# Attention phase of a two-layer encoder: key norm factors computed in all 512 columns, and a third w_o unit beside the last head pair

**Trace summary.** The page is one execution under the profiler, slowest core; times in us unless marked ns, Lnnn a source line. Parts: engine busy times, 40 slices in busy tenths (PEclk is TensorE's granted clock), DMA queues, the critical chain, the costliest instruction groups (busy, mean ns, idle before and its releaser), DMA issues.

```text
span 1858.1 us, 26529 instructions
## 1 busy us (share of the span) xinstructions
PE 1848.1 (99%) x10116; PEld 1581.6 (85%) x10116; DVE 1310.8 (71%) x2086; ACT 819.9 (44%) x1344; POOL 292.3 (16%) x247
## 2 busy tenths in 40 slices
PE   9999999999999999999999999999999999999999
PEld 7898988977688988989889898898777788989889
DVE  7686865975466867768767686686776666868666
ACT  5343443643244433435534343465655543433333
POOL 0210401203301203102021130111111002104011
PEclk9999999999999999999999999999999999999999
DMA  5244236632032222348323223662222232332356
GB/s 186 75 142 119 91 114 173 166 127 91 23 114 102 102 97 86 114 123 229 102 74 131 91 91 114 181 156 86 70 80 79 74 114 74 113 110 90 111 159 162
DMA packets 79737, 210.70 MB, mean 113 GB/s; under 512 B 15144, under 2 KB 28105, under 8 KB 79626
## 3 DMA queue, kind: packets, MB, share of 16 engines
q1 hardware_dynamic: 56800, 182.48, 28.6%
q0 software_dynamic: 9216, 16.78, 5.3%
q10 hardware_dynamic: 13610, 9.93, 1.9%
HBM read 190.29 MB, written 3.93 MB: 105 GB/s over the span
## 4 chain that ended last, share of the span: by engine, by line
PE 98%; DVE 1%; ACT 0%; DMA 0%; issue 0%; SPq 0%; ACTq 0%; DVEq 0%
PE bank L1290 25%; PE bank L1292 25%; PE bank L1291 25%; PE bank L1242 6%; PE bank L1245 5%; PE bank L1246 5%; PE bank L1402 1%; PE bank L1569 1%; PE bank L1553 1%; PE bank L1415 1%; PE bank L1393 1%; PE bank L1423 0%; PE bank L1541 0%; PE bank L1382 0%; DMA x<-in_x_tokens 0%; PE bank L1345 0%
## 5 line engine op out<-in xcount | busy, mean ns | idle before, releaser
L1290 PE MATMUL bank<-xh,whr 128*128 128x512 f32 x1408 | 551.5, 392 | 2.3 <-DVE wlr L466 1.0
L1291 PE MATMUL bank<-xl,whr 128*128 128x512 f32 x1408 | 549.1, 390 | 0.0
L1292 PE MATMUL bank<-xh,wlr 128*128 128x512 f32 x1408 | 549.0, 390 | 0.0
L457 ACT ACTIVATE whr<-rest 128x512 fp32r<-128x512 f32 (+1 forms) x445 | 273.2, 616 | 455.4 <-PE bank L1292 445.5
L466 DVE TENSOR_TENSOR wlr<-rest,whr 128x512 fp32r<-128x512 f32 (+1 forms) x445 | 323.3, 730 | 124.5 <-ACT whr L457 121.7
L1290 PE MATMUL bank<-hsh,whr 128*128 128x256 f32 x1232 | 349.1, 283 | 0.4 <-issue 0.3
L1291 PE MATMUL bank<-hsl,whr 128*128 128x256 f32 x1232 | 348.6, 283 | 0.0
L1292 PE MATMUL bank<-hsh,wlr 128*128 128x256 f32 x1232 | 348.6, 283 | 0.0
L1290 PEld LDWEIGHTS bank<-xh,whr 128*128 128x128 f32 x1408 | 265.1, 188 | 60.0 <-issue 2.1
L1292 PEld LDWEIGHTS bank<-xh,wlr 128*128 128x128 f32 x1408 | 265.0, 188 | 55.7
L1291 PEld LDWEIGHTS bank<-xl,whr 128*128 128x128 f32 x1408 | 265.1, 188 | 55.4 <-issue 1.0
(11 more groups left out here) (188 smaller groups left out, 2114.6 us busy)
## 6 DMA issues: line engine op xcount, KB each, us to landing
rest<-in_ffn_w_up SPq DMA_DIRECT2D x62, 512.0 KB, 4.7
rest<-in_ffn_w_gate SPq DMA_DIRECT2D x61, 512.0 KB, 3.8
rest<-in_ffn_w_down SPq DMA_DIRECT2D x54, 512.0 KB, 4.6
raw_area<-in_ffn_w_gate SPq DMA_DIRECT2D x26, 512.0 KB, 3.7
raw_area<-in_ffn_w_up SPq DMA_DIRECT2D x26, 512.0 KB, 4.7
raw_area<-in_ffn_w_down SPq DMA_DIRECT2D x26, 512.0 KB, 4.6
raw_area<-in_w_qkv SPq DMA_DIRECT2D x24, 512.0 KB, 3.4
rest<-rest POOLq DMA_DIRECT2D x38, 256.0 KB, 4.6
```

The source lines that it names most:

```text
L457: act.activation(whr[:, at:at + st.kb, :].rearrange("p k c -> p (k c)"), weights(st, buf)[:, 0, :], ACT.Copy).then_inc(high, 1)
L1290: pe.matmul(out, whr[:, at, :], hi, start=start, stop=False, skip_group_check=onto)
L1291: pe.matmul(out, whr[:, at, :], lo, start=False, stop=False, skip_group_check=onto)
L1292: return pe.matmul(out, wlr[:, at, :], hi, start=False, stop=stop, skip_group_check=onto)
```

**Old kernel.**

| what | before |
| --- | --- |
| median of three runs | 1862.9 us |
| the profiled execution: its time, its span | 1859.85 us, 1858.1 us |
| TensorE matmul busy | 1848.1 us (99%) |
| VectorE busy, ScalarE busy | 1310.8 us (71%), 819.9 us (44%) |
| TensorE / VectorE / ScalarE busy from 1200 to 1400 us (attention) | 200.0 / 146.2 / 116.0 us |
| one pair of heads, from one value transpose to the next (1370.35 to 1396.60 us in the chain) | 26.25 us |
| the only idle time of TensorE that the waits show from 1180 to 1520 us | 2.0 us at 1460 us, in the w_o units beside the last pair, for ScalarE |
| ScalarE, one pass over 128x512 (squares of the keys) | 0.63 us |
| VectorE, reciprocal of 128x2 | 0.16 us |
| granted TensorE clock | full in the whole span |

**Computes.**

```python
def rmsnorm(x, g):
    y = x * lax.rsqrt(jnp.mean(x * x, axis=-1, keepdims=True) + EPS)
    return y * g

def na_mixer(xn, w_qkv, gq, gk, rpb, w_o):
    qkv = (xn @ w_qkv).reshape(B, L, 3, N_HEADS, HEAD_DIM)     # 16 heads of 64
    q, k, v = rmsnorm(qkv[:, :, 0], gq), rmsnorm(qkv[:, :, 1], gk), qkv[:, :, 2]
    ...
        sc = einsum(q_r, k_blk) * scale + bias                  # masked to 16 columns
        p = softmax(sc)
        out = einsum(p, v_blk)
    return out @ w_o
```

**Change tried.** The keys' mean of squares is one matmul of a 128x128 block matrix (1/64 within a head, zero elsewhere; set by four small fills) with the squared keys, so that the mean comes out in every column. ScalarE takes the square root of all 128x512, VectorE the reciprocal of all 128x512, and the keys are multiplied by it. `key_factor` and the widening copy go. The queries' means keep the old form, four small products, now in a hook of their own. In VectorE's order the queries' small reciprocal stands between the keys' product and the moving out of the values. Beside the last pair a third w_o unit is worked on, its weights are split before the last scores are used, and the hooks are spread over three units.

```diff
+                if attends and not projects:
+                    split_high(act, by["w_o"], 0, 2)
...
                 if projects:
-                    act.wait_ge(ms_mm, p + 1)
-                    act.activation(rqk[:, :, :, :], bank[3][:, 0:4 * TT].rearrange("p (a t h) -> p a t h", a=2, t=TT),
-                                   ACT.Sqrt, bias=cst[:, C_EPS:C_EPS + 1]).then_inc(ms_std, 1)
+                    act.wait_ge(k_mean, p + 1)
+                    act.activation(rk[:, :], bank[3][:, :], ACT.Sqrt, bias=cst[:, C_EPS:C_EPS + 1]).then_inc(k_std, 1)
                     if attends:
                         act.wait_ge(s_mm, 4 * p)
                     act.activation(qh[:, :], qt[:, :], ACT.Copy).then_inc(qh_done, 1)
+                    act.wait_ge(q_mean, p + 1)
+                    act.activation(rq[:, :, :], bank[3][:, 0:2 * TT].rearrange("p (t h) -> p t h", t=TT), ACT.Sqrt,
+                                   bias=cst[:, C_EPS:C_EPS + 1]).then_inc(q_std, 1)
                     act.wait_ge(kn_done, p + 1)
...
                 if projects:
-                    dve.wait_ge(ms_std, p + 1)
-                    dve.reciprocal(rqk[:, :, :, :], rqk[:, :, :, :]).then_inc(rqk_done, 1)
-                    dve.wait_ge(rqk_done, p + 1)
-                    dve.tensor_copy(kwide[:, :, :].rearrange("p t (h c) -> p t h c", h=2),
-                                    rqk[:, 1, :, :].unsqueeze(3).to_broadcast([P, TT, 2, HD])).then_inc(kw_done, 1)
-                    dve.wait_ge(kb_mm, p + 1)
-
-                    dve.scalar_tensor_tensor(out=kt[:, :], in0=kt[:, :], scalar=gqk[:, 0:1], in1=bank[3][:, :],
+                    dve.wait_ge(k_std, p + 1)
+                    dve.reciprocal(rk[:, :], rk[:, :]).then_inc(rk_done, 1)
+                    dve.wait_ge(rk_done, p + 1)
+                    dve.scalar_tensor_tensor(out=kt[:, :], in0=kt[:, :], scalar=gqk[:, 0:1], in1=rk[:, :],
                                              op0=ALU.mult, op1=ALU.mult).then_inc(kn_done, 1)
+                    dve.wait_ge(q_std, p + 1)
+                    dve.reciprocal(rq[:, :, :], rq[:, :, :]).then_inc(rq_done, 1)
                     if attends:
                         dve.wait_ge(v_mm, p)
                     scaled(ph, p, 2, vt[:, :], unit_bank(ph, p, 2))
...
-                def squares_mean():
-                    pe.wait_ge(sqq_done, p + 1)
+                def key_mean():
                     pe.wait_ge(sqk_done, p + 1)
+                    pe.wait_ge(heads_done, 4)
                     if attends:
                         pe.wait_ge(vs_done, p)
-                    for a_, sq in enumerate((sqq, sqk)):
-                        for t in range(TT):
-                            at = a_ * 2 * TT + 2 * t
-                            last = pe.matmul(bank[3][:, at:at + 2], sq[:, t * P:(t + 1) * P], cst[:, C_HEAD:C_HEAD + 2],
-                                             start=True, stop=True)
-                    last.then_inc(ms_mm, 1)
-
-                def key_factor(pair=p):
-
-                    pe.wait_ge(kw_done, pair + 1)
+                    pe.matmul(bank[3][:, :], heads[:, :], sqk[:, :], start=True, stop=True).then_inc(k_mean, 1)
+
+                def query_mean():
+                    pe.wait_ge(sqq_done, p + 1)
+                    pe.wait_ge(k_std, p + 1)
                     for t in range(TT):
-                        last = pe.matmul(bank[3][:, t * P:(t + 1) * P], kwide[:, t, :], ident, start=True, stop=True)
-                    last.then_inc(kb_mm, 1)
+                        last = pe.matmul(bank[3][:, 2 * t:2 * t + 2], sqq[:, t * P:(t + 1) * P],
+                                         cst[:, C_HEAD:C_HEAD + 2], start=True, stop=True)
+                    last.then_inc(q_mean, 1)
...
-                    unit(ph, 0, 0, waits=parts, ks=ks, hooks={1: leftovers, 2: first_scores, 6: lambda: scores(1)})
+                    unit(ph, 0, 0, waits=parts, ks=ks, hooks={1: leftovers, 2: first_scores})
                     pe.wait_ge(evac, ph.group0 - 1 + EVAC_CREDIT)
-                    unit(ph, 0, 1, ks=ks, hooks={0: lambda: (turn(0), turn(1)), 3: first_values,
-                                                 4: lambda: (turn(2), turn(3)), 5: lambda: second_values(p - 1)})
+                    unit(ph, 0, 1, ks=ks, hooks={1: lambda: scores(1), 4: lambda: (turn(0), turn(1))})
+                    pe.wait_ge(vs_done, PAIRS)
+                    unit(ph, 0, 2, ks=range(6), hooks={0: first_values, 2: lambda: (turn(2), turn(3)),
+                                                               4: lambda: second_values(p - 1)})
                     for j in range(2):
                         unit(ph, 0, j, waits=parts, ks=[KD - 1])
+                    unit(ph, 0, 2, waits=parts, ks=range(6, KD))
                     return
...
-                unit(ph, p, 2, hooks={1: second_scores, 4: first_values, 5: squares_mean, 7: key_factor})
+                unit(ph, p, 2, hooks={1: second_scores, 4: first_values, 5: key_mean, 7: query_mean})
                 turn(2)
                 turn(3)
```

More of the change, by code:

```diff
@@ L237, in build_trunk @@
         ident = cst[:, C_ID:C_ID + P]
+        heads = small[:, 5 * P:6 * P]
         def region(rows):
@@ L275, in build_trunk @@
         own.close()
-        (wh2, wl2, qt, kt, vt, sqq, sqk, vs, qh, ql, kh, kl, braw, bmask, sc, pt, oh, ol, rsum, nmax, rqk,
-         kwide) = region([
+        (wh2, wl2, qt, kt, vt, sqq, sqk, vs, qh, ql, kh, kl, braw, bmask, sc, pt, oh, ol, rsum, nmax, rq,
+         rk) = region([
             ("wh2", [P, KD, P], F32R), ("wl2", [P, KD, P], F32R), ("qt", [P, TOK]), ("kt", [P, TOK]), ("vt", [P, TOK]),
@@ L282, in build_trunk @@
             ("oh", [P, KD, TOK], F32R), ("ol", [P, KD, TOK], F32R), ("rsum", [P, 2, 2]), ("nmax", [P, 2, 2]),
-            ("rqk", [P, 2, TT, 2]), ("kwide", [P, TT, P])])
+            ("rq", [P, TT, 2]), ("rk", [P, TOK])])
         wh, wl = wh + [wh2], wl + [wl2]
@@ L317, in build_trunk @@
         t_mm, t_done, oh_done, ol_done = sem("t_mm"), sem("t_done"), sem("oh_done"), sem("ol_done")
[L318 to L321, removed]
+        sqq_done, sqk_done, heads_done = sem("sqq_done"), sem("sqk_done"), sem("heads_done")
+        q_mean, q_std, rq_done, k_mean, k_std, rk_done = (sem("q_mean"), sem("q_std"), sem("rq_done"), sem("k_mean"),
+                                                          sem("k_std"), sem("rk_done"))
+        kn_done, v_mm, vs_done = sem("kn_done"), sem("v_mm"), sem("vs_done")
         qh_done, ql_done, kh_done, kl_done = sem("qh_done"), sem("ql_done"), sem("kh_done"), sem("kl_done")
@@ L334, in unit_bank @@
                 return (0, 1, 2 if isinstance(i, int) and i == 0 else 0)[j]
+            if ph.name == "w_o" and isinstance(i, int) and i == 0:
+                return (0, 1, 3, 2)[j]
             return j
@@ L722, in attention @@
                 elif attends:
+                    probs_t(0)
+                    probs_t(1)
                     exps(2)
                     exps(3)
-                    probs_t(0)
-                    probs_t(1)
-                    split_high(act, by["w_o"], 0, 2)
                 if projects:
-                    act.wait_ge(ms_mm, p + 1)
-                    act.activation(rqk[:, :, :, :], bank[3][:, 0:4 * TT].rearrange("p (a t h) -> p a t h", a=2, t=TT),
-                                   ACT.Sqrt, bias=cst[:, C_EPS:C_EPS + 1]).then_inc(ms_std, 1)
+                    act.wait_ge(k_mean, p + 1)
+                    act.activation(rk[:, :], bank[3][:, :], ACT.Sqrt, bias=cst[:, C_EPS:C_EPS + 1]).then_inc(k_std, 1)
                     if attends:
@@ L758, in body @@
                             split_high(act, *ahead(ph, i, j, last))
-                        if ph.name in NORM_OF and isinstance(i, int) and i == 0 and j < 2:
+                        if ph.name == "w_o" and isinstance(i, int) and i == 0 and j < 2:
+                            if j == 1:
+                                evacuate(ph, i, 0)
+                                evacuate(ph, i, 1)
+                        elif ph.name in NORM_OF and isinstance(i, int) and i == 0 and j < 2:
                             if j == 0:
@@ L1093, in maxima @@
                         dve.scalar_tensor_tensor(out=sc[:, h, t, :], in0=bank[4 + h % 2][:, t * SEQ:(t + 1) * SEQ],
-                                                 scalar=rqk[:, 0, 2 * s + t, a_:a_ + 1],
+                                                 scalar=rq[:, 2 * s + t, a_:a_ + 1],
                                                  in1=bmask[:, a_, (2 - 2 * t) * GRID_W:(6 - 2 * t) * GRID_W],
@@ L1115, in attention @@
                     if not attends:
+                        dve.wait_ge(f_mm, 1)
+                        for h in range(2):
+                            for g in range(2):
+                                dve.memset(heads[h * HD:(h + 1) * HD, g * HD:(g + 1) * HD], 1.0 / HD if g == h else 0.0)\
+                                   .then_inc(heads_done, 1)
```

(49 more changed lines are left out.)

**Forecast.** The prediction took TensorE to bound the attention phase, with VectorE's late move of the values holding the next unit. Its sum was 7 x 1.55 - 0.9 - 2.0 = +8 us, so 1871 us, range 1865 to 1877 us.

**Outcome.** New time over old: 1.0073, so slower.

The changed kernel took 1876.8 us (median of six runs, 1870.62 to 1879.79) beside 1862.42 us for the kernel before (median of six): a ratio of 1.0073, 95% interval 1.006 to 1.0086, or about 13.6 us slower. The forecast was 1871 us, with a range of 1865 to 1877 us. The profiled execution took 1876.29 us, with a span of 1874.5 us.

What follows compares the result with a forecast made beforehand.

Steps and rivals of the forecast that it cites:

- the 3.35 us reciprocal on VectorE: Keys' factors on VectorE: 128x512 reciprocal takes 3.35 us, delaying the values' move and the next pair's query unit.
- The stall of a pair: Query unit after pairs 1 to 7: starts 1.55 us later than before; new TensorE stall of about 2.5 us.
- The steps: Between pairs: table load ends 1417.02 us, reciprocal near 1421.0, keys' product 1421.8, queries' reciprocal 1422.0, values' move 1422.7.
- The gain on TensorE: Attention pairs on TensorE: fewer small products, one added 512-column product; 0.84 + 0.89 - 0.86, about 0.9 us freed per pair.
- The first pair: After pair 0: its values have a bank of their own, so 0.9 us is gained.
- The step that failed: Beside the last pair: third w_o unit gives TensorE work during 2.0 us of idle time; 2.0 us taken off.
- The term that was missing: TensorE's clock in the attention stage: the prediction's sum has no term for it.
- the first term: Unit starts after pairs 1 to 7: 7 x 1.55 us added to the time.

**Why the direction was right and the size too small.**

The prediction forecast 8 us more, in a range of 1865 to 1877 us; measured were 13.6 us more, 1876.8 us. The range held only just: three of the six runs lay above it.

**The main cause: the 3.35 us reciprocal on VectorE.** The prediction said that the reciprocal over all 512 columns delays VectorE's move of the values, and that the next pair's query unit, which writes the same PSUM bank, waits for it after seven of the eight pairs. The trace shows seven waits of TensorE of 2.05 to 2.11 us there, and a pair of 27.72 us in place of 26.25 us. That this one instruction makes the change a loss was shown by shortening it to 16 columns and keeping everything else: 1856.24 us, under the kernel before, with no wait between pairs. Moving the values out ahead of the reciprocal doesn't help: that kernel took 1904.64 us, because the keys then come later, ScalarE copies the probabilities only after the keys, and TensorE waits 4.04 us or more for them in each of seven pairs.

**The stall of a pair: right.** The forecast was that a unit starts 1.55 us later per pair; measured were 27.72 - 26.25 = 1.47 us, seven times, 10.3 us. The steps held too: the prediction took it that the load of ScalarE's table for the square root ends where it did, and it ends 22.1 us after the start of the pair's first unit both before the change and after it; from there to the start of the next pair's unit 5.7 us were forecast and 5.6 us measured. TensorE stands idle 2.05 to 2.11 us of that, where 2.5 us were forecast.

**The gain on TensorE: right in kind, somewhat too large.** The forecast was 0.9 us per pair from fewer small products. With the reciprocal short, a pair gained 0.72 us. In the changed kernel itself the gain only makes TensorE arrive earlier at the wait.

**The first pair: its 0.9 us did not come.** The values of the first pair have a bank of their own, so the prediction counted its gain in full. But the transposes of these values, in the next pair's query unit, wait for the same late move, by 1.24 us. From the start of the stage to the first scores the kernel before took 19.79 us and the changed one 20.41 us: 0.6 us lost. With the reciprocal over 16 columns the same way took 19.04 us, so 0.75 us would have been gained.

**The step that failed: 2.0 us off for the third w_o unit.** The prediction took the idle time beside the last pair as gained. The kernel before with the w_o part of the change alone took 1861.9 us, ratio 0.9999 (0.9987 to 1.0011), and its stage 0.2 us more: the 1.97 us of idle time went, and two waits of 1.1 us for the split weights of the following units came. The idle time was moved, not removed. The prediction looked only at the wait that the new unit fills, and not at what the units behind it need.

**The term that was missing: the clock.** The sum treated a stall as its own length. After some of the seven waits the granted clock of TensorE fell from 2.4 to 1.2 GHz for about 3 us; two falls in one trace and one in another cost about 1.5 us each. With eight dummy matmuls in each wait, which leave 0.2 to 0.3 us of it and so don't delay the unit, the stage ran at full clock in both traces and took 268.57 and 268.74 us, against 270.35 and 271.74 us. The Trainium skill, on the page "TensorE: Matmul & The Clock Gate", section "What's actually happening", says that the clock is gated between these two levels by how busy TensorE has been; the rows here agree: the granted clock was 1.00 or 0.50 of full speed on either side of a fall, and each fall came behind a wait. The mean clock was 0.997 to 0.999 in all twelve runs of the changed kernel and 1.000 in ten of the fourteen with the waits filled. In the times of whole runs the filled kernel was 3.3 us faster by the medians, but with overlapping intervals. That not every wait brings a fall, three of fourteen in the two traces, stays unexplained.

The stage of the profiled run thus adds up: 10.3 us of seven later starts, 0.6 us at the first pair, 0.2 us of w_o, and 3.0 us of two falls of the clock are 14.1 us, where 271.74 - 257.80 = 13.94 us were measured; the medians of whole runs differ by 13.6 us. The forecast of 8 us had the first term, nothing for the clock, and two gains, 0.9 and 2.0 us, that did not come.

**What to carry to other kernels.**

An instruction that is cheap for 16 columns isn't cheap for 512: before work is moved from a small tile to a wide one to spare the busiest engine, follow what stands behind it on its own engine up to the next bank that TensorE waits for. Before the order there is changed, look for what else stands behind the long instruction; here each of the two orders that were run had a victim. And a gap that is filled on TensorE counts as gained only when the weights of the units behind it can still be ready in time; here two new waits of 1.1 us for weights took back the 1.97 us.

**What the runs showed of the hardware.**

VectorE's reciprocal of 128x512 took 3.35 us, and of 128x8 0.20 us, about 6.3 ns per further column; a product of two 128x512 tensors and a scalar took 0.75 us. The Trainium skill, on the page "VectorE: DVE Perf Modes", section "First, the fixed hardware budget", says that the reciprocal is an iterative division with repeats; the ratio of 3.35 to 0.75 us agrees in kind.

Waits of TensorE of 2.05 to 2.11 us, seven in a run, were followed by a fall of the clock two times in one trace and once in another, and each fall cost about 1.5 us; the kernel before had a single wait of 1.97 us in the attention and no fall there; with waits of 4.04 to 4.72 us the clock fell each of seven times. Outside the attention, near 354 us, the clock fell with waits of 1.86, 2.61, 2.89 and 3.16 us, one in each of four traces, and did not with waits of 1.71 and 1.81 us in two others. So of waits of the same length some were followed by a fall and some were not.
